# VectorE's gated product of the small job placed ahead of four low-part splits, in the last unit of each pair

### What does this kernel compute?

```python
def swiglu(h, wg, wu, wd):
    return (jax.nn.silu(h @ wg) * (h @ wu)) @ wd

def moe_ffn(h, router, wg, wu, wd):
    logits = jnp.einsum('bld,de->ble', h, router).astype(jnp.float32)
    top_v, top_i = lax.top_k(logits, TOP_K)          # TOP_K = 2
    w = jax.nn.softmax(top_v, axis=-1)
    comb = jnp.sum(jax.nn.one_hot(top_i, N_EXPERTS, dtype=jnp.float32) * w[..., None], axis=-2)
    comb = comb.astype(h.dtype)
    y = jnp.zeros_like(h)
    for e in range(N_EXPERTS):                       # 8 experts, 1024 -> 3584 -> 1024, float32
        y = y + comb[..., e:e + 1] * swiglu(h, wg[e], wu[e], wd[e])
    return y
```

### What does the change do?

VectorE's order in the last unit (n = 6) of each pair: the four splits that stood between the big job's last hidden part and the small job's product are taken out there and made right behind the product, together with the one that stood there already. No instruction is added or taken away, and no other engine's order changes.

```diff
                     dve.tensor_tensor(hb[:, :], PJ[1][:, :], sg[:, :], ALU.mult).then_inc(hm_done, 1)
                     if n == UNITS - 1:
                         hT_part(b, n)
-                        used(4)
                     elif n:
                         used(5)
                     else:
...
                     dve.wait_ge(small_silu, t * UNITS + (n + 1))
                     dve.wait_ge(piece_used, t * JOB + (6 * n + 2 if n else 4))
                     dve.tensor_tensor(hbs, SB[1][:, 0:256], sgs, ALU.mult).then_inc(small_hm, 1)
-                used(1)
+                used(5)
                 if t < SMALLS - 1:
                     xg_part(b + 1, True)
                 used(2)
```

### What did one profiled run look like?

One profiled execution on the slowest core, in us unless ns is written; L12 is line 12 of the kernel. 1 busy time (PEld: TensorE's weight loads), 2 busy tenths in 40 slices (PEclk: granted clock), 3 DMA queues, 4 the chain that ended last, 5 costly groups with the idle time before them and its releaser, 6 DMA issues.

```text
span 1532.4 us, 24533 instructions
## 1 busy us (share of the span) xinstructions
PE 1484.1 (97%) x9616; PEld 1180.7 (77%) x9616; DVE 926.8 (60%) x1519; ACT 741.9 (48%) x1153; POOL 1.6 (0%) x10
## 2 busy tenths in 40 slices
PE   8999999999999999989999899999999999999995
PEld 7978899999999789967666576676677666766763
DVE  5778676666457777576456374664575564746543
ACT  6347655444443565455345344544454454445443
POOL 0000000000000000000000000000000000000000
PEclk9999999999999999989999999999999999999997
DMA  8252345545542531099999999999999999999992
GB/s 339 108 200 103 126 151 167 183 163 170 182 151 95 208 111 56 1 375 421 420 420 422 420 408 405 421 420 421 420 420 420 420 421 420 417 413 420 420 421 82
DMA packets 62752, 450.59 MB, mean 294 GB/s; under 512 B 6960, under 2 KB 7088, under 8 KB 8624
## 3 DMA queue, kind: packets, MB, share of 16 engines
q1 hardware_dynamic: 62208, 447.84, 73.2%
q10 hardware_dynamic: 432, 1.23, 0.2%
HBM read 447.99 MB, written 1.05 MB: 293 GB/s over the span
## 4 chain that ended last, share of the span: by engine, by line
PE 77%; DMA 14%; DVE 6%; issue 2%; ACT 1%; DVEq 0%; SPq 0%; ACTq 0%
PE pj L1573 16%; PE pj L1575 15%; PE pj L1574 15%; PE s L2012 8%; DMA raw<-m_u 8%; DMA raw<-m_d 6%; PE ob L2035 4%; DVE w_lo L1415 3%; PE tp L1575 2%; PE tp L1573 2%; PE tp L1574 2%; PE ob L1582 1%; PE ob L1678 1%; ACT w_hi L568 1%; PE s L1641 1%
## 5 line engine op out<-in xcount | busy, mean ns | idle before, releaser
L1415 DVE TENSOR_TENSOR w_lo<-raw,w_hi 128x1024 fp32r<-128x1024 f32 x336 | 397.6, 1221 | 311.3 <-ACT w_hi L568 306.6
L568 ACT ACTIVATE w_hi<-raw 128x1024 fp32r<-128x1024 f32 x336 | 339.2, 1056 | 111.5 <-PE pj L1575 52.6
L1573 PE MATMUL pj<-x_hi,w_hi 128*128 128x272 f32 (+1 forms) x1120 | 329.1, 294 | 2.6 <-DVE x_lo L1029 1.2
L1575 PE MATMUL pj<-x_hi,w_lo 128*128 128x272 f32 (+1 forms) x1120 | 320.3, 286 | 0.0
L1574 PE MATMUL pj<-x_lo,w_hi 128*128 128x272 f32 (+1 forms) x1120 | 320.0, 286 | 0.0
L558 ACT ACTIVATE w_hi<-raw 128x1024 fp32r<-128x1024 f32 (+1 forms) x180 | 187.1, 1042 | 147.8 <-PE pj L1575 147.7
L920 DVE TENSOR_TENSOR w_lo<-raw,w_hi 128x1024 fp32r<-128x1024 f32 (+1 forms) x180 | 217.0, 1208 | 39.2 <-ACT w_hi L558 38.3
L1573 PEld LDWEIGHTS pj<-x_hi,w_hi 128*128 128x128 f32 x1120 | 210.4, 188 | 7.3 <-DVE w_lo L920 2.2
L1574 PEld LDWEIGHTS pj<-x_lo,w_hi 128*128 128x128 f32 x1120 | 210.9, 188 | 0.8
L1575 PEld LDWEIGHTS pj<-x_hi,w_lo 128*128 128x128 f32 x1120 | 210.9, 188 | 0.0
L2012 PE MATMUL s<-raw,outb 128*64 128x256 f32 x1792 | 206.2, 382 | 0.0
(11 more groups left out here) (314 smaller groups left out, 1640.6 us busy)
## 6 DMA issues: line engine op xcount, KB each, us to landing
raw<-m_g SPq DMA_DIRECT2D x112, 1024.0 KB, 15.7
raw<-m_u SPq DMA_DIRECT2D x112, 1024.0 KB, 16.1
raw<-m_d SPq DMA_DIRECT2D x112, 1024.0 KB, 16.5
raw<-w_in SPq DMA_DIRECT2D x40, 1024.0 KB, 5.0
raw<-f_g SPq DMA_DIRECT2D x11, 1024.0 KB, 4.9
raw<-f_u SPq DMA_DIRECT2D x11, 1024.0 KB, 4.8
raw<-w_out SPq DMA_DIRECT2D x8, 1024.0 KB, 4.8
raw<-f_d SPq DMA_DIRECT2D x8, 1024.0 KB, 4.8
```

The source lines that it names most:

```text
L568: act.activation(ring(w_hi, i, 4, 256), expert_half(at, i % 2), ACT.Copy).then_inc(hi_done, 1)
L1415: dve.tensor_tensor(ring(w_lo, i, 4, 256), src, ring(w_hi, i, 4, 256).bitcast(F32), ALU.subtract).then_inc(lo_done, 1)
L1573: pe.matmul(out, l_hi, r_hi, start=first, stop=False)
L1575: return pe.matmul(out, l_lo, r_hi, start=False, stop=last)
```

### How fast was the old version?

| | |
|---|---|
| time, median of 3 runs (lowest to highest) | 1532.42 us (1532.3 to 1532.56) |
| profiled execution: its own time | 1534.25 us |
| profiled execution: its span | 1532.4 us |
| granted TensorE clock, mean | 0.986 |
| busy: TensorE matmul / weight load | 97% / 77% |
| busy: VectorE / ScalarE | 60% / 48% |
| DMA: share of 16 engines' span by the weights' queue | 73.2% |
| DMA: mean rate over the span | 294 GB/s |
| chain that ended last, by engine | TensorE 77%, DMA 14%, VectorE 6%, issue 2%, ScalarE 1% |

### Did it help?

The kernel needs nearly the same time, 0.39% less.

| | before | after |
|---|---|---|
| time, median of 6 runs each (lowest to highest), us | 1532.49 (1531.74 to 1534.55) | 1527.01 (1526.57 to 1527.75) |
| ratio to before, 95% interval | | 0.9961 (0.9948 to 0.9973) |
| profiled execution: its own time / its span, us | 1534.25 / 1532.4 | 1526.97 / 1525.1 |
| granted TensorE clock, mean | 0.986 | 0.989 |
| busy: TensorE matmul / VectorE / ScalarE | 97% / 60% / 48% | 97% / 61% / 49% |

The kernel became 5.5 us faster by the medians. The two spans differ by 7.3 us, because the profiled execution of before lies 1.8 us above its median; what follows divides the 7.3 us.

What follows compares the result with a forecast made beforehand. DMA, at about 420 GB/s nearly throughout, was taken to hold a TensorE that runs ahead. 2.0 us directly, 1 of clock and about 4 of the earlier 14 made 7 us, so 1525.4 us, between 1521.5 and 1530.2.

Steps and rivals of the forecast that it cites:

- The last pair's 2.0 us of waiting lie directly on the path: Last pair's end: TensorE's 2.04 us idle before the small job's last transposes counts fully, 2.0 us.
- The four splits, now behind the product, slip by at most 0.42 us: VectorE at each pair's end: the low-part splits are delayed by at most the product's own 0.42 us.
- They are needed later than that: Pair's end: the four splits' results are needed later than their slip of at most 0.42 us.
- 1 us comes back from the clock: TensorE's lowered clock after waits: part comes back with the wait, counted as 1 us in the sum.
- Most of the gain at the earlier ends is lost, because transfers hold a TensorE that runs ahead: Three earlier ends: TensorE gains 10.6 us and some 3 of clock; about 4 of 14 reaches the end.
- DMA gives back its dips, some 3 us: DMA below 420 GB/s: dips of 1.7 and 0.6 us, some 3 us with smaller ones, can be regained.
- Slack of 2 to 5 us between landing and use: Beside DMA's dips: estimated 2 to 5 us between a transfer's landing and its use.
- The sum 2.0 + 1 + 4: Whole gain: 2.0 us directly, 1 of clock, about 4 of the earlier ends' 14; 7 us.
- The forecast's way to a slower kernel: TensorE, ahead, meets several short waits, each followed by lowered clock costing 3.3 us; near 1536 us; slower: chance 0.03.

### Why was the prediction right, and where its accounts were loose?

The main cause is shown. VectorE works in program order, and before the change the small job's gated product stood behind four splits (the low parts of the big job's weights) that wait for the last two pieces of the pair's big job to land. In the last pair its input was ready at 1494.73 us and it began only at 1499.73. TensorE stood still 12.6 us for it over the four pairs, 2.04 us of that in the last. With the product ahead of the splits in every pair these waits are gone and the kernel took 1527.01 us instead of 1532.49, ratio 0.9961 (0.9948 to 0.9973). The forecast was 1525.4 us, within 1521.5 to 1530.2.

- **The last pair's 2.0 us of waiting lie directly on the path: right.** With the new order in the last pair alone the kernel took 1530.75 us against 1533.26 of the kernel before, measured beside it, ratio 0.9978 (0.9968 to 0.9989); TensorE came to the transposes when it had before (1498.24 against 1498.16 us) and went on at once.
- **The four splits, now behind the product, slip by at most 0.42 us: right. They are needed later than that: right for the last pair alone, not with the full change.** With the last pair alone changed they began at 1495.33 instead of 1494.97, and TensorE waited for none. With the full change the product did not hold them up, but TensorE, which arrived earlier, waited for the first of them, 0.52 us in its row.
- **1 us comes back from the clock: right in kind, 1.5 us in size.** After the wait of 2.04 us the last down projection's matmuls ran at about 0.43 us from one to the next instead of 0.23, at a granted clock of 0.50 between 1502 and 1504 us, which is 1.2 GHz in place of 2.4. From the transposes to the end of that projection it took 7.61 us before and 6.08 with the wait gone from the last pair alone. The Trainium skill, page "TensorE: Matmul & The Clock Gate", Part 1, gives 1.2 GHz for an array that has been idle; the trace agrees, with its 0.50 after the wait.
- **Most of the gain at the earlier ends is lost, because transfers hold a TensorE that runs ahead: right.** TensorE was to gain 10.6 us of waits and some 3 us of clock there. It arrived at the last end 4.55 us earlier. The clock of 0.94 and 0.95 at the first end rose to 1.00. The rest turned into new waits: ScalarE's for landings of the gate weights rose from 35.3 to 83.7 us, and TensorE's for splits in the gate and up projections from 4.4 to 10.9. One of these took 2.8 us, with a mean clock of 0.89 from 1020 to 1050 us, 3.3 us of TensorE's time; DMA stayed at 419 GB/s there, so the transfers lost nothing by it. When, on top of the change, one of the three products was left out of the big job's gate and up projections in three units of each pair, some 45 us of matmuls, the kernel took 1526.64 us against 1527.01: TensorE no longer sets the pace. The Trainium skill, page "DMA: Bandwidth & Descriptors", section "Specifications", gives 435 GB/s as the ceiling on SBUF's side and about 358 as HBM's limit per core, half of a stack's 716. The 420 GB/s of this kernel, which runs on one core, lie below the first and above the second; for one core at work the measurement decides.
- **DMA gives back its dips, some 3 us: right for the transfers, too much for the landings, which gained 1.8 us.** The dips of 396 and 411 GB/s were filled to 420, and 1.4 MB less was left to move after 1470 us, 3.4 us at 420 GB/s. But the last big pieces landed at 1492.12 instead of 1493.88 us, and the 16 DMA engines no longer ran out together: at 1494 to 1496 us they were busy 0.64 of the time, where before they were all busy. Even of these 1.8 us some 0.6 may be chance: with the last pair alone changed, where nothing earlier differs, the pieces had landed at 1493.30.
- **Slack of 2 to 5 us between landing and use, an estimate: 2.0 us, at its low end.** From the landing of the last big pieces to the first matmul that uses them it took 6.51 us before (1493.88 to 1500.39) and 2.46 after (1492.12 to 1494.58): 4.05 us less, of which 2.04 are the wait taken away. With the 1.76 us of landing that makes 3.8 us for the earlier ends, against 4 in the sum; but 3 of dips and 2 to 5 of slack would add up to 5 to 8, so that the 4 does not follow from them.
- **The sum 2.0 + 1 + 4: close, but it does not say that the 4 of the earlier ends need the last end too.** With the new order in the three earlier pairs alone TensorE was ready at the last end 4.95 us sooner, at 1493.21 us, and then waited 4.73 us for the product behind the splits, which is tied to the last landings; that kernel took 1532.69 us, ratio 0.9995 (0.9986 to 1.0004), not to be told from before. By the spans the last pair alone brought 3.3 us, the others alone 1.8, both together 7.3: some 2.2 us need both. By the medians it is 2.5, 0.6 and 5.5: 2.4 us.

At the last down projection's end the 7.35 us between the two traces are 4.55 of earlier arrival, 2.04 of the wait, and 1.53 of the clock, less 0.77 by which TensorE newly waits there for the first of the splits (its first matmul starts 0.97 us behind the transposes' start instead of 0.19). That the product's time is what matters is shown by a kernel with two of the splits ahead and two behind it in every pair: the last pieces landed as with the full change (1492.14 us), but TensorE waited for the product at all four ends, 8.6 us in all, and the kernel took 1529.68 us, in between.

The forecast's way to a slower kernel, many short waits each with a lowered clock, appeared once, at 1020 to 1050 us, while DMA went on at 419 GB/s. The predicted 7 us agree with the profiled pair's 7.3 us; by the medians the gain is 5.5 us, 1.5 less than predicted. The difference lies in the profiled execution of before, which was 1.8 us above its median; in which of the terms above these 1.8 us sit is not shown.

### What carries over to other kernels?

On an engine that works in program order, look for a small operation whose inputs are ready and whose reader stands idle, but which is queued behind work that waits for a transfer; moving it ahead costs the others only its own duration. Before adding such gains over the stages, ask what paces the stage: under a saturated DMA queue a lead of TensorE is worth only the dips that it fills and the distance between landing and use at the end, and it reaches the end only if nothing there ties it to the last landing again. Change all the places together before judging: three of the four places alone could not be told from nothing here.

### What did the runs show that I had not expected?

A longer wait cost more clock, and the shortest none: without a wait the last projection took 6.08 us from the transposes on, after 1.21 us of idleness (two of the splits ahead of the product) 6.07, after 2.04 us 7.61, and after 4.73 us 8.01. These are single traces. So with the earlier pairs alone changed, 0.4 us of the 2.2 us by which the last pieces landed earlier were given away again at the end. And taking work from TensorE lowered its mean granted clock, from 0.989 to 0.983, so that less idle time appeared than work had been taken away (27 us against some 45 us).
